# Gating each v block one tile later, and moving the router's keys and exponentials in a hybrid decoder block

## The chip, the cores and the metric

One core of a Trainium2 chip runs the whole kernel in one launch. The metric is the device time of one execution in microseconds (us). TensorE is called PE here, VectorE DVE, ScalarE ACT, GpSimd POOL and SyncE, which only issues transfers, SP.

## What is computed

A decoder block for 256 tokens of width 1024: two gated token mixers (not touched by the change), and then a product-key mixture of 16384 small experts, which is where the change lies. Cut to that part:

```python
def peer(xn, wq, subkeys, u, v):                 # per chunk of 128 tokens
    q = (xc @ wq).reshape(128, 8, 2, 128)        # 8 heads, 2 halves
    sc = einsum('thpd,pkd->thpk', q, subkeys)    # scores against 128 keys a side
    sv, si = top_k(sc, 16)
    cand = sv[:, :, 0, :, None] + sv[:, :, 1, None, :]
    cv, ci = top_k(cand.reshape(128, 8, 256), 16)
    e = i1 * 128 + i2                            # 16 experts per head and token
    g = softmax(cv)
    act = gelu(einsum('td,thkd->thk', xc, u[e]))
    return einsum('thk,thkd->td', g * act, v[e])
```

## The kernel before, in words

The experts are not gathered. All 128 blocks of 128 experts are computed densely for all 256 tokens, and the softmax weights, zero for experts that were not chosen, are multiplied in between. So there are two long runs of tiles:

- The **u stage**: 128 tiles (`u_tile`), each 24 matmuls of 256 columns. Two tiles fill a bank, and ACT evacuates it with a gelu into `big` (`gelu_pair`).
- The **v stage**: 128 tiles (`v_tile`), each 12 matmuls of 512 columns, accumulated in four banks over all tiles. The last two tiles are `last_two`, ordered by output part.

Every 512 KB weight tile is loaded by SP into `raw` (4 slots) and split for exact float32 products: ACT copies it to `hi` (`loop_hi`), DVE subtracts to get `lo` (`loop_lo`). `hi` and `lo` have SPLIT = 3 slots, so `loop_hi` of tile n waits until PE has finished tile n-3. In the v stage the activations in `big` are split the same way into `auxh` (`w_hi`, ACT, line 1224) and `auxl` (`w_lo`, DVE, line 1912), also three slots. PE needs both halves of both before it starts a tile.

The softmax weights reach `big` in two ways. For tokens 0 to 127 PE builds them from one-hot matrices (`g_group`), with `squares_b` and `relu_b` on ACT and `keys_equal`, `rows_a`, `add_parts` and `weigh` on DVE, one group for every two tiles. This lasts from the end of the u stage's first part through the first 62 steps of the v stage. For tokens 128 to 255 POOL scatters the weights into a table in DRAM (`scatter`, one indirect transfer of 128 values each, 128 in all), SP loads the table block by block into `gring` (GRING = 4 slots), and DVE multiplies block m with it (`gate_block(m)`, line 1926). `w_hi_gated(b)` on ACT waits until blocks 0 to b have been gated.

Every engine's order is written out by hand, as loops over 12 tiles. Of one step j of the v stage:

- ACT: (`squares_b` if j is even), `w_hi_gated(j+2)`, (`relu_b` if j is odd), `loop_hi` of tile j+3
- DVE: `w_lo(j+2)`, (even: `add_parts`, `keys_equal`; odd: `weigh`, `rows_a`), `loop_lo` of tile j+3, `gate_block(j+4)`
- PE: (even: `g_group`), `v_tile(j+1)`

The groups' pieces, those in parentheses, end with step 61 (keys after step 55, rows after step 57, ACT's two after step 59).

The router lies inside the first 62 tiles of the u stage. DVE interleaves its pieces with `loop_lo` by hand: `spread(n)` does all `loop_lo` of tiles up to n. Its pieces are `choose_keys` (top 16 of 128, both sides of a head), `choose_pairs(c, n)` (top 16 of 256 for two heads, with a `spread(n-1)` and `spread(n)` ahead of and behind its last two instructions), `from_best`, `numbers`, `weights` and `addresses`. POOL does `pair_sum` and `pick` between its scatters. ACT does three exponentials (`weights_exp`), which need another function table than gelu: one table load before, one after. EXP_AT says at which tiles.

Of the kernel before, what the change touches and what calls it, by code (L numbers as in the profile page):

```python
# [36 lines left out]
NH = 8  # L37
# [6 lines left out]
NBLK = 128  # L44
# [13 lines left out]
N_PRE = 78  # L58
N_ALL = N_PRE + 2 * NBLK
RING = 4  # L60
SPLIT = 3
# [5 lines left out]
HALF = NBLK // 2  # L67
GRING = 4
EARLY = 7
EXP_AT = (4, 18, 50)  # L70


PARAMS = dict(g2=8, qg=64, kgc=64, kgs=128, posk=16, posv=16, w2k=128, w2v=128, subk=256, gw=192)
# [17 lines left out]
def build(nc, x_d, wpre_d, u_d, v_d, par_d, cst_d, kep_d, out_d):  # L91
    with ExitStack() as ctx:
# [157 lines left out]
        def S(name):  # L250
            if name not in N:
                N[name] = sem(name)
            return N[name]
# [664 lines left out]
        def _(act):  # L918
# [274 lines left out]
            def loop_hi(i, n):  # L1193

                act.wait_ge(loaded[splits(n) % RING], i * (16 * (UNROLL // RING)) + 16 * (splits(n) // RING + 1))
                act.wait_ge(tile_used, i * UNROLL + (n - SPLIT + 1))
                act.activation(hi[:, slot(n), :], raw[:, splits(n) % RING, :], ACT.Copy).then_inc(hi_done, 1)  # L1197

            def gelu_pair(i, j, base):

                if (base + j) % 2:
                    act.wait_ge(tile_used, i * UNROLL + (N_PRE + base + j + 1))
                    act.activation(big[:, bass.ds(i * (UNROLL * T) + (base + j - 1) * T, 2 * T)],
                                   u_bank[(base + j) // 2 % 3][:, :], ACT.Gelu_apprx_tanh).then_inc(S("bank45_read"), 1)
# [46 lines left out]
            act.wait_ge(S("h_saved"), 16 * TB)  # L1251
            def weights_exp(z, b, c0, c1):

                j = EXP_AT[z]
                act.preload_act_table_set(LN_EXP)
                loop_hi(0, N_PRE + j + SPLIT)
                act.wait_ge(S("router_d"), z + 1)
                of_heads = gwt[:, c0 * 16:c1 * 16]
                act.activation(of_heads, of_heads, ACT.Exp, scale=rs2[:, b:b + 1]).then_inc(S("router_exp"), 1)
                loop_hi(0, N_PRE + j + 1 + SPLIT)  # L1260
                act.preload_act_table_set(GELU)
                gelu_pair(0, j + 1, 0)

            def u_steps(j0, j1):

                for j in range(j0, j1):
                    u_step(0, j)

            u_steps(0, EXP_AT[0])
            weights_exp(0, 1, NH, NH + 2)  # L1270
            u_steps(EXP_AT[0] + 2, EXP_AT[1])
            weights_exp(1, 1, NH + 2, 2 * NH)
            u_steps(EXP_AT[1] + 2, EXP_AT[2])
            weights_exp(2, 0, 0, NH)
            u_steps(EXP_AT[2] + 2, ROUTER - 2)
            for j in range(ROUTER - 2, ROUTER):
                loop_hi(0, N_PRE + j + SPLIT)
            act.wait_ge(S("bank67_read"), 2)
# [44 lines left out]
        def _(dve):  # L1323
# [339 lines left out]
            def sc_out(j):  # L1663

                dve.wait_ge(S("key_scores"), j + 1)
                dst = sc.rearrange("p (b h s k) -> p h s b k", b=2, h=8, s=2)[:, j]
                dve.tensor_copy(dst, bank[6 + j % 2][:, :].rearrange("p (s b k) -> p s b k", s=2, b=2)).then_inc(S("sc_out"), 1)
# [45 lines left out]
            def spread(upto):  # L1713

                while nxt_tile[0] < upto:
                    loop_lo(0, N_PRE + nxt_tile[0] + SPLIT)
                    nxt_tile[0] += 1

            def choose_keys(c):

                k2 = [slice((2 * c + p_) * 16, (2 * c + p_ + 1) * 16) for p_ in range(2)]
                chains(top16([(sc[:, (2 * c + p_) * P:(2 * c + p_ + 1) * P], tkv[:, k2[p_]], key_at[:, k2[p_]])
                              for p_ in range(2)], P))
# [3 lines left out]
            def keys_ready():  # L1727

                dve.wait_ge(dve_step, own[0])
                dve.memset(smx[:, 0:1], 0.0).then_inc(S("keys_chosen"), 1)  # L1730
# [5 lines left out]
            def choose_pairs(c, tile):  # L1736

                cc = (c, c + 1)
                c16 = [slice(z * 16, z * 16 + 16) for z in cc]
                dve.wait_ge(S("pair_sums"), place(c) + 2)  # L1740
                ops = top16([(stg[cc[x] % 4], cval[:, c16[x]], pair_col[:, c16[x]]) for x in range(2)], 256)
                chains(ops[:-2])
                spread(tile - 1)
                dve.wait_ge(dve_step, own[0])
                for op in ops[-2:]:
                    op().then_inc(S("pairs_chosen"), 1)
                spread(tile)
# [18 lines left out]
            def numbers(c0, c1, tile0, tile1):  # L1766

                of_heads = slice(c0 * 16, c1 * 16)
                of_keys = slice(c0 * 32, c1 * 32)
                dve.wait_ge(S("pairs_chosen"), place(c1 - 1) + 1)  # L1770
                link(dve.tensor_scalar(pair_row[:, of_heads], pair_col[:, of_heads], 4, None, ALU.logical_shift_right))
                link(dve.tensor_scalar(pair_col[:, of_heads], pair_col[:, of_heads], 15, None, ALU.bitwise_and))
                dve.tensor_copy(caf[:, of_heads], pair_row[:, of_heads])
                dve.tensor_copy(cbf[:, of_heads], pair_col[:, of_heads])
                link(dve.tensor_copy(tki[:, of_keys], key_at[:, of_keys]))
                for c in range(c0, c1):
                    if place(c) >= 2:
                        dve.wait_ge(S("key_numbers"), 2 * (place(c) - 1))
                    for side, pl in enumerate((caf, cbf)):
                        dve.tensor_tensor(eq[c % 2][side], places,  # L1780
                                          pl[:, c * 16:c * 16 + 16].unsqueeze(2).broadcast_to([P, 16, 16]),
                                          ALU.is_equal).then_inc(S("placed"), 1)
                    spread(tile0 + ((tile1 - tile0) * (c - c0 + 1)) // (c1 - c0))
                    if c > c0:
                        sum_picked(c - 1)
                sum_picked(c1 - 1)
                dve.wait_ge(S("key_numbers"), 2 * (place(c1 - 1) + 1))
# [16 lines left out]

            keys_ready()
            spread(1)
            sc_out(NH - 1)
            choose_pairs(NH, 4)
            from_best(NH, NH + 2)
            numbers(NH, NH + 2, 4, 6)  # L1810
            weights(0, NH, NH + 2)
            dve.wait_ge(S("cleared"), 16 * 16)
            addresses(NH, NH + 2)
            dve.wait_ge(S("sc_out"), NH)
            choose_keys(2 * NH - 1)
            keys_ready()
            spread(8)
            choose_keys(0)
            spread(9)
            for z in range(3):  # L1820
                choose_pairs(NH + 2 + 2 * z, 12 + 3 * z)
            from_best(NH + 2, 2 * NH)
# [85 lines left out]
            def w_lo(i, b):  # L1908

                s = (V0 + b) % SPLIT  # L1910
                dve.wait_ge(S("whi_done"), i * UNROLL + (b + 1))
                dve.tensor_tensor(auxl[:, s * T:(s + 1) * T], big[:, bass.ds(i * (UNROLL * T) + b * T, T)],  # L1912
                                  auxh[:, s * T:(s + 1) * T].bitcast(F32), ALU.subtract).then_inc(S("wlo_done"), 1)
# [8 lines left out]
            def gate_block(i, m):  # L1922

                dve.wait_ge(gate_in[m % GRING], i * (16 * (UNROLL // GRING)) + 16 * (m // GRING + 1))
                of_block = big[:, bass.ds(i * (UNROLL * T) + (m * T + P), P)]
                dve.tensor_tensor(of_block, of_block, gring[:, m % GRING, :], ALU.mult).then_inc(S("gated"), 1)
# [5 lines left out]
            gate_block(0, 1)  # L1932
            w_lo_tokens(0, 1, "whi_done", 1, "wlo_done")
            gate_block(0, 2)
            gate_block(0, 3)
            w_lo(0, 1)
            dve.wait_ge(S("bank45_read"), NH + NBLK // 2)
            weigh(0, NGRP, GT)
# [3 lines left out]
            def v_step(i, j):  # L1942
                w_lo(i, j + SPLIT - 1)
                loop_lo(i, V0 + j + SPLIT)
                gate_block(i, j + GRING)

            def v_step_g(i, j, keys=True, rows=True):
                g = NGRP + 1 + j // 2
                w_lo(i, j + SPLIT - 1)
                if j % 2 == 0:  # L1950
                    add_parts(i, g, GT)
                    if keys:
                        keys_equal(i, g + 3, GT)
                else:
                    weigh(i, g, GT)
                    if rows:
                        rows_a(i, g + 2, GT)
                loop_lo(i, V0 + j + SPLIT)
                gate_block(i, j + GRING)

            each_tile(dve, HALF - 16, v_step_g)
            for j in range(HALF - 16, HALF - 2):
                v_step_g(0, j, keys=j < HALF - 8, rows=j < HALF - 6)
            each_tile(dve, HALF - 2, lambda i, j: v_step(i, HALF - 2 + j))
            w_lo(0, NBLK - 2)
            loop_lo(0, V0 + NBLK - 1)
            w_lo(0, NBLK - 1)
            dve.wait_ge(S("h_back"), 16 * TB)
            for z, (b, c, w) in enumerate(out_parts_v):
# [6 lines left out]
        def _(pool):  # L1976
# [74 lines left out]
                pair_sum(c)  # L2051
            pick(NH)
            pick(NH + 1)
            pool.wait_ge(S("router"), 1)
            pool.wait_ge(S("chosen"), 1)
            scatter(5)
            pool.wait_ge(S("keys_chosen"), 2)
            pair_sum(2 * NH - 2)
            pair_sum(2 * NH - 1)
            scatter(8)  # L2060
# [143 lines left out]
```

## Time and profile before

| | |
|---|---|
| median of 3 runs | 1025.72 us (1025.67 to 1025.76) |
| the profiled execution's own time | 1025.72 us |
| its span in the profile | 1023.9 us |
| granted TensorE clock | 1.00 |
| PE busy | 1015.5 us, 99% of the span |
| DVE, ACT, POOL busy | 79%, 61%, 32% |
| u stage | about 272 us to 658 us of the span |
| v stage | about 658 us to 1021 us |

The span runs from the first to the last instruction; 1.8 us of the execution lie outside it. In a timeline each row gives the start in us from the span's beginning, the duration, the engine, the line, the operation, and in brackets the engine's idle time ahead of it with what ended that. Instructions of one engine overlap a little: the next may start before the one ahead has written its last element, so what an instruction occupies is the distance between two starts, and what another engine waits for is its end.

### The profile page before, as it was taken

The numbers are of one execution on the slowest core, as the hardware profiler recorded it, in microseconds if no ns is written. First come the engines' busy times: TensorE is split into PE (matmuls) and PEld (weight loads), VectorE is DVE, ScalarE is ACT, GpSimd is POOL, SyncE is SP. The second block draws the span as 40 slices with busy tenths as digits, with TensorE's granted clock in tenths as the row PEclk, the third lists the DMA queues.
The fourth block names the chain that finished last, engine by engine and source line by source line (L and its number), as shares of the span: only waits on it lengthen the run. The fifth ranks groups of instructions, "written<-read, shape, count | busy, mean of one in ns | idle before, by whom it ended". The sixth has DMA issues, their size and how long they took to land.

```text
span 1023.9 us, 21132 instructions
## 1 busy us (share of the span) xinstructions
PE 1015.5 (99%) x6814; PEld 922.0 (90%) x6814; DVE 806.8 (79%) x1631; ACT 629.4 (61%) x1128; POOL 328.6 (32%) x227
## 2 busy tenths in 40 slices
PE   8999999999999999999999999999999999999998
PEld 7798989999999999999999999988888888888887
DVE  6768786778899998996677667799999986666665
ACT  6456776665555444557666777777777765454543
POOL 0010321008268776977777777100000000000000
DMA  8664565556467576667676766566656666666663
GB/s 335 255 217 152 188 201 171 188 177 211 144 173 197 164 196 178 179 185 170 175 172 164 167 171 175 164 214 202 198 196 205 197 236 222 217 216 221 210 222 118
DMA packets 89474, 198.22 MB, mean 194 GB/s; under 512 B 26320, under 2 KB 42832, under 8 KB 89424
## 3 DMA queue, kind: packets, MB, share of 16 engines
q1 hardware_dynamic: 68544, 188.99, 55.7%
q0 software_dynamic: 20736, 8.46, 7.2%
q8 instruction: 26, 0.43, 0.2%
q10 hardware_dynamic: 144, 0.14, 0.1%
q14 instruction: 24, 0.20, 0.1%
HBM read 187.01 MB, written 10.55 MB: 193 GB/s over the span
## 4 chain that ended last, share of the span: by engine, by line
PE 87%; DVE 7%; POOL 3%; issue 1%; DMA 1%; ACT 1%; SPq 0%; ACTq 0%; DVEq 0%
PE bank L886 34%; PE bank L830 9%; PE bank L832 8%; PE bank L831 8%; DVE lo L1686 3%; PE bank L384 2%; PE bank L843 2%; PE bank L385 2%; PE bank L386 2%; PE bank L450 2%; POOL gate_d L2045 2%; PE bank L770 2%; PE bank L454 1%; PE bank L466 1%; PE bank L468 1%
## 5 line engine op out<-in xcount | busy, mean ns | idle before, releaser
L1197 ACT ACTIVATE hi<-raw 128x1024 fp32r<-128x1024 f32 x253 | 268.4, 1061 | 284.5 <-PE bank L832 149.3
L1686 DVE TENSOR_TENSOR lo<-raw,hi 128x1024 fp32r<-128x1024 f32 x253 | 321.1, 1274 | 136.9 <-ACT hi L1197 136.7
L830 PE MATMUL bank<-xhi,hi 128*128 128x256 f32 x1024 | 291.6, 285 | 1.4 <-DVE lo L1686 1.4
L832 PE MATMUL bank<-xhi,lo 128*128 128x256 f32 x1024 | 289.9, 283 | 0.0
L831 PE MATMUL bank<-xlo,hi 128*128 128x256 f32 x1024 | 289.7, 283 | 0.0
L2045 POOL DMA_INDIRECT gate_d<-chosen_w,chosen_at x128 | 232.0, 1812 | 69.1 <-issue 45.7
L830 PEld LDWEIGHTS bank<-xhi,hi 128*128 128x128 f32 x1024 | 196.6, 192 | 1.9 <-issue 1.9
L831 PEld LDWEIGHTS bank<-xlo,hi 128*128 128x128 f32 x1024 | 196.4, 192 | 0.0
L832 PEld LDWEIGHTS bank<-xhi,lo 128*128 128x128 f32 x1024 | 196.3, 192 | 0.0
L886 PE MATMUL bank<-hi,auxh 128*128 128x512 f32 x504 | 157.3, 393 | 0.5 <-DVE auxl L1919 0.4
L886 PE MATMUL bank<-hi,auxl 128*128 128x512 f32 x504 | 155.6, 390 | 0.0
L886 PE MATMUL bank<-lo,auxh 128*128 128x512 f32 x504 | 155.6, 390 | 0.0
L886 PEld LDWEIGHTS bank<-hi,auxl 128*128 128x128 f32 x504 | 94.6, 188 | 20.1
L886 PEld LDWEIGHTS bank<-lo,auxh 128*128 128x128 f32 x504 | 94.6, 188 | 19.9
L1334 DVE TENSOR_TENSOR lo<-raw,hi 128x1024 fp32r<-128x1024 f32 x73 | 90.2, 1244 | 26.5 <-ACT hi L931 26.1
L886 PEld LDWEIGHTS bank<-hi,auxh 128*128 128x128 f32 x504 | 92.2, 188 | 18.4 <-issue 0.5
L931 ACT ACTIVATE hi<-raw 128x1024 fp32r<-128x1024 f32 x73 | 77.1, 1058 | 47.1 <-PE bank L454 19.2
L1212 ACT ACTIVATE oneB<-kep,eT 128x128 fp32r<-128x128 f32 x256 | 81.0, 389 | 0.0
L1912 DVE TENSOR_TENSOR auxl<-big,auxh 128x256 fp32r<-128x256 f32 x127 | 53.5, 421 | 3.9 <-ACT auxh L1224 3.6
L384 PE MATMUL bank<-xhi,hi 128*128 128x256 f32 x192 | 56.2, 293 | 0.0
L385 PE MATMUL bank<-xlo,hi 128*128 128x256 f32 x192 | 54.2, 283 | 0.0
L386 PE MATMUL bank<-xhi,lo 128*128 128x256 f32 x192 | 54.2, 282 | 0.0
(393 smaller groups left out, 1489.4 us busy)
## 6 DMA issues: line engine op xcount, KB each, us to landing
raw<-u_d SPq DMA_DIRECT2D x128, 512.0 KB, 3.4
raw<-v_d SPq DMA_DIRECT2D x128, 512.0 KB, 3.3
raw<-wpre_d SPq DMA_DIRECT2D x70, 512.0 KB, 4.4
gate_d<-big POOLq DMA_DIRECT2D x16, 512.0 KB, 5.4
gring<-gate_d SPq DMA_DIRECT2D x128, 64.0 KB, 3.0
big<-wpre_d SPq DMA_DIRECT2D x8, 512.0 KB, 8.6
gate_d<-chosen_w,chosen_at POOLq DMA_INDIRECT x128
big<-x_d SPq DMA_DIRECT2D x4, 256.0 KB, 4.1
```

Source lines behind the costliest of these rows:

```text
L384: pe.matmul(out, wh, xh, start=(k == 0), stop=False)
L385: pe.matmul(out, wh, xl, start=False, stop=False)
L830: pe.matmul(out, wh, xhi[:, k, :], start=(k == 0), stop=False)
L831: pe.matmul(out, wh, xlo[:, k, :], start=False, stop=False)
L832: m = pe.matmul(out, wl, xhi[:, k, :], start=False, stop=(k == KT - 1))
L886: m = pe.matmul(bank[2 * b + f][:, :], a_, w_[:, s, f * 512:(f + 1) * 512], start=(first and st_ == 0), stop=False, skip_group_check=True)
L931: act.activation(hi[:, slot(n), :], raw[:, splits(n) % RING, :], ACT.Copy).then_inc(hi_done, 1)
L1197: act.activation(hi[:, slot(n), :], raw[:, splits(n) % RING, :], ACT.Copy).then_inc(hi_done, 1)
L1212: m = act.activation(oneB[:, g % 2, t, :], iota, ACT.Square, bias=i2, scale=-1.0)
L1334: dve.tensor_tensor(lo[:, slot(n), :], raw[:, splits(n) % RING, :], hi[:, slot(n), :].bitcast(F32), ALU.subtract).then_inc(lo_done, 1)
L1686: dve.tensor_tensor(lo[:, slot(n), :], raw[:, splits(n) % RING, :], hi[:, slot(n), :].bitcast(F32), ALU.subtract).then_inc(lo_done, 1)
L2045: pool.indirect_dma_start(gate_d, bass.IndirectOffsetOnAxis(chosen_at[:, d:d + 1], 0), chosen_w[:, P + d:P + d + 1], None, compute_op=ALU. ...
```

## The change

Four edits: (1) the three exponentials sit at tiles 8, 20 and 51 instead of 4, 18 and 50, and each is now one piece, table load, exponential, table load, where two `loop_hi` used to lie between. (2) On DVE the choice of keys for head 15 and for the first head of the other token block is made ahead of the first `choose_pairs` instead of behind it, and the `spread` counts follow. (3) POOL waits for those keys before its first scatters and issues 3 there instead of 5. (4) In the v stage `gate_block` handles block j+3 in step j instead of block j+4; one of the four gatings ahead of the loop falls away, and the last step of the loop takes in what was written out after it.

```diff
-EXP_AT = (4, 18, 50)
+EXP_AT = (8, 20, 51)
...
             def weights_exp(z, b, c0, c1):
 
-                j = EXP_AT[z]
                 act.preload_act_table_set(LN_EXP)
-                loop_hi(0, N_PRE + j + SPLIT)
                 act.wait_ge(S("router_d"), z + 1)
                 of_heads = gwt[:, c0 * 16:c1 * 16]
                 act.activation(of_heads, of_heads, ACT.Exp, scale=rs2[:, b:b + 1]).then_inc(S("router_exp"), 1)
-                loop_hi(0, N_PRE + j + 1 + SPLIT)
                 act.preload_act_table_set(GELU)
-                gelu_pair(0, j + 1, 0)
...
-            u_steps(EXP_AT[0] + 2, EXP_AT[1])
+            u_steps(EXP_AT[0], EXP_AT[1])
...
             keys_ready()
             spread(1)
+            choose_keys(0)
             sc_out(NH - 1)
-            choose_pairs(NH, 4)
+            spread(2)
+            dve.wait_ge(S("sc_out"), NH)
+            choose_keys(2 * NH - 1)
+            keys_ready()
+            spread(3)
+            choose_pairs(NH, 6)
             from_best(NH, NH + 2)
-            numbers(NH, NH + 2, 4, 6)
+            numbers(NH, NH + 2, 6, 9)
             weights(0, NH, NH + 2)
             dve.wait_ge(S("cleared"), 16 * 16)
             addresses(NH, NH + 2)
-            dve.wait_ge(S("sc_out"), NH)
-            choose_keys(2 * NH - 1)
-            keys_ready()
-            spread(8)
-            choose_keys(0)
-            spread(9)
             for z in range(3):
                 choose_pairs(NH + 2 + 2 * z, 12 + 3 * z)
...
             gate_block(0, 2)
-            gate_block(0, 3)
             w_lo(0, 1)
...
                 w_lo(i, j + SPLIT - 1)
                 loop_lo(i, V0 + j + SPLIT)
-                gate_block(i, j + GRING)
+                gate_block(i, j + SPLIT)
...
                 loop_lo(i, V0 + j + SPLIT)
-                gate_block(i, j + GRING)
+                gate_block(i, j + SPLIT)
...
-            each_tile(dve, HALF - 2, lambda i, j: v_step(i, HALF - 2 + j))
-            w_lo(0, NBLK - 2)
-            loop_lo(0, V0 + NBLK - 1)
+            each_tile(dve, HALF - 1, lambda i, j: v_step(i, HALF - 2 + j))
             w_lo(0, NBLK - 1)
...
             pick(NH + 1)
+            pool.wait_ge(S("keys_chosen"), 2)
             pool.wait_ge(S("router"), 1)
             pool.wait_ge(S("chosen"), 1)
-            scatter(5)
-            pool.wait_ge(S("keys_chosen"), 2)
+            scatter(3)
             pair_sum(2 * NH - 2)
```

## Rows read from the trace of the kernel before

**Rows 1.** The page's first part: engine, busy us, share of the span, instructions.

```profile
PE 1015.5 (99%) x6814; PEld 922.0 (90%) x6814; DVE 806.8 (79%) x1631; ACT 629.4 (61%) x1128; POOL 328.6 (32%) x227
```

**Rows 2.** Waits of PE, 272 to 1024 us: sum, times, longest.

```profile
PE bank L830 <- DVE lo L1686: 1.4, 3, 0.6
```

**Rows 3.** Chain that ended last: start, us, piece; the v stage and its end.

```profile
832.49 5.53 PE bank L886 x24
838.42 176.88 PE bank L886 x780
...
1015.30 5.45 PE bank L901 x24
```

**Rows 4.** Timeline of DVE at the start of the v stage.

```profile
657.55 0.49 DVE L1926 TENSOR_TENSOR big<-big,gring 128x128 f32<-128x128 f32 x2
658.22 0.29 DVE L1919 TENSOR_TENSOR auxl<-big,auxh 128x128 fp32r<-128x128 f32 x1 [0.17 <-ACT auxh L1235]
...
661.56 0.43 DVE L1912 TENSOR_TENSOR auxl<-big,auxh 128x256 fp32r<-128x256 f32 x1 [0.24 <-ACT auxh L1224]
661.90 0.69 DVE L1864 TENSOR_REDUCE gsum<-bank 128x256 f32<-128x512 f32 x1
662.50 0.41 DVE L1848 TENSOR_TENSOR same<-kep,eT 128x256 f32<-128x256 f32 x1
662.84 1.22 DVE L1686 TENSOR_TENSOR lo<-raw,hi 128x1024 fp32r<-128x1024 f32 x1
663.97 0.28 DVE L1926 TENSOR_TENSOR big<-big,gring 128x128 f32 x1
664.17 0.42 DVE L1912 TENSOR_TENSOR auxl<-big,auxh 128x256 fp32r<-128x256 f32 x1
664.51 0.42 DVE L1871 TENSOR_TENSOR big<-gsum,big 128x256 f32 x1
664.85 0.69 DVE L1856 TENSOR_TENSOR oneA<-same,gw 128x512 fp32r<-128x512 f32 x1
665.45 1.22 DVE L1686 TENSOR_TENSOR lo<-raw,hi 128x1024 fp32r<-128x1024 f32 x1
```

**Rows 5.** Timeline of ACT at the start of the v stage.

```profile
655.50 0.63 ACT L1218 ACTIVATE oneB<-oneB 128x512 fp32r<-128x512 f32 x1
656.04 0.29 ACT L1235 ACTIVATE auxh<-big 128x128 fp32r<-128x128 f32 x1
657.87 0.31 ACT L1235 ACTIVATE auxh<-big 128x128 fp32r<-128x128 f32 x1 [1.54 <-DVE big L1926]
...
661.00 0.41 ACT L1224 ACTIVATE auxh<-big 128x256 fp32r x1
661.31 1.04 ACT L1197 ACTIVATE hi<-raw 128x1024 fp32r<-128x1024 f32 x1
...
664.42 1.26 ACT L1212 ACTIVATE oneB<-kep,eT 128x128 fp32r<-128x128 f32 x4
```

**Rows 6.** Timeline of ACT in the router's first part.

```profile
283.57 1.28 ACT L1255 ACT_TABLE_LOAD   x1
284.89 1.06 ACT L1197 ACTIVATE hi<-raw 128x1024 fp32r<-128x1024 f32 x1
...
294.50 0.58 ACT L1203 ACTIVATE big<-bank 128x512 f32<-128x512 f32 x1
296.41 1.06 ACT L1197 ACTIVATE hi<-raw 128x1024 fp32r<-128x1024 f32 x1 [1.33 <-PE bank L832]
```

**Rows 7.** Timeline of DVE in the router's first part.

```profile
276.39 0.75 DVE L1700 MAX8 big<-big 128x8 f32<-128x256 f32 x2 [0.49 <-POOL big L2025]
...
279.29 2.34 DVE L1686 TENSOR_TENSOR lo<-raw,hi 128x1024 fp32r<-128x1024 f32 x2
...
290.51 1.46 DVE L1764 TENSOR_REDUCE big<-big 128x16 f32<-128x256 f32 x4
...
292.91 0.48 DVE L1700 MAX8 big<-big 128x8 f32<-128x128 f32 x2
```

More of the change, by code:

```diff
@@ L1270, in _ @@
             weights_exp(0, 1, NH, NH + 2)
-            u_steps(EXP_AT[0] + 2, EXP_AT[1])
+            u_steps(EXP_AT[0], EXP_AT[1])
             weights_exp(1, 1, NH + 2, 2 * NH)
-            u_steps(EXP_AT[1] + 2, EXP_AT[2])
+            u_steps(EXP_AT[1], EXP_AT[2])
             weights_exp(2, 0, 0, NH)
-            u_steps(EXP_AT[2] + 2, ROUTER - 2)
+            u_steps(EXP_AT[2], ROUTER - 2)
             for j in range(ROUTER - 2, ROUTER):
```

## The prediction

> **What bounds the kernel now.** I read the page's busy times first. PE is busy for 1015.5 of 1023.9 us [rows 1], so an edit off PE can win next to nothing, and the question is only whether it makes PE wait. Then the waits of PE over the u and v stages: the one repeated wait is for `loop_lo`, three times, 1.4 us in all [rows 2]. That is about all that a better order in the u stage could give back. Third the chain that ended last: through the v stage it is PE alone. It repeats every 838.42 - 832.49 = 5.93 us for two tiles and one group, and then runs 780 matmuls, 65 tiles, in 176.88 us, 2.72 us a tile [rows 3]. Last the timelines of DVE and ACT in the v stage, because that is where the change puts a new dependency inside every tile. The reader is to see there how much of the 5.93 and the 2.72 us the two engines need, and what they now wait for: before the change each of them waits only for PE's pace, and the spare time is small.
>
> **The v stage: what moves.** Before, step j gates block j+4, and ACT needs that block in step j+2. Now step j gates block j+3, the last thing DVE does in the step, and ACT needs it at once, in step j+1, for `w_hi(j+3)`. Behind that instruction on ACT stand `relu_b` (odd steps) and `loop_hi` of tile j+4; for `w_hi` waits `w_lo(j+3)`, the first thing in DVE's next step, and for `loop_hi` waits `loop_lo(j+4)`, after which DVE gates block j+4. So a ring closes that goes round once per tile: `w_hi`, `loop_hi`, `loop_lo`, `gate_block`, `w_hi`. PE is not in it. Before the change the same ring had two tiles to go round in. The ring's length has to be compared with PE's time per tile.
>
> What each piece occupies, start to start on DVE [rows 4]: `w_lo` 0.34, `add_parts` 0.60, `keys_equal` 0.34, `loop_lo` 1.13, `gate_block` 0.20 (it ends 0.29 after its start: two together take 0.49), `weigh` 0.34, `rows_a` 0.60. These sum to 5.22 us for an even and an odd step, under PE's 5.93, as long as DVE never waits. On ACT [rows 5]: `w_hi` 0.31 with its result after 0.40 (661.00 to 661.41), `relu_b` 0.54 (655.50 to 656.04), `squares_b` 1.26; `loop_hi` ends 1.06 after its start [rows 6].
>
> The handovers are not free. DVE to ACT: the first of two gatings that start at 657.55 ends at 657.84, and ACT starts at 657.87 [rows 4, 5], 0.03. ACT to DVE: 657.87 + 0.31 = 658.18 to 658.22, 0.04 [rows 5, 4]. The dearest that I find is 661.41 to 661.56, 0.15, behind `squares_b`, which overlaps it. I take 0.03 to 0.04, since in the new ring ACT waits with an empty pipe, as at 657.87; 0.15 bounds it from above.
>
> *Odd step*, from the start of `w_hi` at 0: `relu_b` 0.31, `loop_hi` 0.85 to 1.91, so `loop_lo` can start at 1.94. DVE meanwhile has `w_lo` at 0.44, `weigh` 0.78, `rows_a` 1.12 and is free at 1.72, so ACT is the later. `gate_block` 3.07, ends 3.36, next `w_hi` 3.39. `squares_b` stands ahead of that one, but runs at the latest from 1.91 to 3.17 and is covered.
> *Even step*: `w_lo` 0.44, `add_parts` 0.78, `keys_equal` 1.38, `loop_lo` 1.72 (`loop_hi` is done at 0.31 + 1.06 = 1.37, so DVE is the later), `gate_block` 2.85, ends 3.14, next `w_hi` 3.17.
> *Sum*: 3.39 + 3.17 = 6.56 us a pair against 5.93, 0.63 too long.
>
> *First half.* Step 0 of DVE starts 0.20 earlier for the gating left out, so its gating starts at 663.77 instead of 663.97, and `w_hi(3)` runs at 664.09, `w_hi(4)` 3.39 later at 667.48, `w_lo(4)` is done at 667.48 + 0.44 + 0.42 = 668.34. PE starts tile 3 at 838.42 - 29 x 5.927 = 666.5 and tile 4 2.77 later, at 669.3. So the lead is 1.0 us, eaten within two pairs. From there to tile 64 are 30 pairs: 30 x 0.63 = 18.9. The last steps drop `keys_equal` three times (3 x 0.34) and `relu_b` once (0.5), together 1.5. That leaves 18.9 - 1.5 - 1.0 = **16.4 us**.
>
> *Second half*, tiles 65 to 126, without group work: 0.31 + 1.06 + 0.03 + 1.13 + 0.29 + 0.03 = 2.85 us a tile against 2.72, so 62 x 0.13 = **8.0 us**. The difference is a small one of two larger numbers: 0.05 us of error is 3 us of the sum.
>
> *Tail.* Before, both last tiles lie ready when PE starts their 24 matmuls, 5.45 us [rows 3], 0.227 each. Now `w_lo(127)` is done one ring, 2.85 us, after `w_lo(126)`. PE does 3 matmuls and waits; 21 are left: 2.85 + 21 x 0.227 = 7.62 instead of 5.45, **2.2 us**.
>
> SP is passed by nothing that matters: it waits for the gating of block j+3 right behind `loop_lo` of that tile, in the same step, and the gate block it then loads is used four steps later; before it was three.
>
> *Bounds.* With 0.15 for the two handovers DVE to ACT of a pair the pair costs 0.24 more and a tile 0.12 more: 30 x 0.24 + 62 x 0.12 = 14.6 us on top. From below, pieces that overlap 0.15 better over a pair and 0.13 over a tile take 4.5 and 8 us off.
>
> [...]
>
> **The u stage.** The DVE work of the router is the same; two choices of keys move ahead of the first pair choice. The exponential on ACT is one piece now: table load 1.28 [rows 6], exponential about 0.3 (a 128x128 operation takes 0.29 [rows 5], and this one is smaller), table load 1.28. At tile 8 ACT is free at 294.50 + 0.58 = 295.1 [rows 6] and can take `loop_hi` of the next tile at 298.0 instead of 296.41. DVE's `numbers` now includes the `loop_lo` of that tile and stands until 299.1. Behind it on DVE: `loop_lo` 1.13, then the sums, weights and addresses (290.51 to 292.91, 2.40), then the first part of the next pair choice (276.39 to 279.29, 2.90) [rows 7], and only then the next `loop_lo`, at 305.5, done at 306.7. PE wants it for the tile that starts three tiles of 2.88 (284.89 to 296.41 are four [rows 6]) behind 296.41, at 305.05. That is a new stall of 1.7 us. In exchange the earlier late `loop_lo` (up to 0.6) goes. The other two exponentials make `loop_hi` late by the same 1.6 us, or 1.0 where no gelu stands ahead, within the two tiles, 5.76 us, that `hi` is ahead. POOL has two scatters fewer ahead of its pair sums, so the router does not end later. Net **+1.1 us**; bounds: -1.4 (all waits gone) to +3 (the held time counts twice).
>
> By the Trainium skill (page "ScalarE: Activation LUTs", section "What ACT_TABLE_LOAD costs") a switch of tables costs about 2.66 us, a load of 1.28 and a drain of 1.38. The trace has the load at 1.28 and the next ACTIVATE 0.04 us behind its end [rows 6], so the drain does not appear here. By the page the piece at tile 8 would hold 2.8 us more, and the sum would be 30.5 instead of 27.7.
>
> **Sum.** 16.4 + 8.0 + 2.2 + 1.1 = 27.7 us. The profiled execution took 1025.72 us, 1.8 us more than its span, and is equal to the median of the runs, so the forecast is 1025.7 + 27.7 = **1053.4 us**, 2.7% slower.
>
> **The rivals.**
> (A) *The ring binds in the first half only.* If it is 2.72 us or less a tile, the 8.0 us vanish, and with them little else: 1045.4. For it: the margin is only 0.13. Against: every piece is a row. Chance 0.08.
> (B) *Handovers cost 0.15.* 1053.4 + 14.6 = 1068. For it: the row at 661.56; against: the row at 657.87. Chance 0.04.
> (C) *Not slower: the gating is early enough after all.* If ACT found the block gated when it came to `w_hi`, the v stage would keep PE's pace, and what is left is the u stage: all of its waits gone at best, 1025.7 - 1.4 = 1024.3, or 1.1 to 3 us above 1025.7. It decides if the pair's ring is under 5.93 us, 0.63 less than the sum, and the tile's under 2.72. For it: DVE's own work is only 5.22 us a pair. Against: in odd steps ACT has done `w_hi` as soon as `loop_hi` ended, at 661.31 + 1.04 = 662.35 [rows 5], well ahead of DVE's gating of that step at 663.97 [rows 4], which the new order forbids. Chance 0.05, of which 0.02 under -0.2%.
> (D) *A table load costs more than its row when two stand almost back to back.* If each took twice its 1.28, the held piece would grow by 2.6 and the forecast with it, 1056.0. For it: before, `loop_hi` lay between the loads. Against: 284.89, 0.04 behind the end of one [rows 6]. The Trainium skill's page "ScalarE: Activation LUTs" has the rule behind it, told above. Chance 0.04.
>
> **How the numbers follow.** My case has 0.79, the rivals 0.21. Under 0.2% (2 us) a measurement of this kernel can't tell a change. The range reaches down to (A) with a shorter pair, 1041, and up to near (B), 1067; it holds my case, (A), (D) and part of (B). Slower: 0.79 + 0.08 + 0.04 + 0.04 = 0.95; (C) gives 0.03 within 0.2% and 0.02 faster.
>
> **What would show it.** In the profile after: DVE's `w_lo` waits for ACT's `w_hi` in nearly every tile, about 0.2 us a time, and ACT's `w_hi` waits for DVE's line of `gate_block`, which it never did in the loop; PE waits for `auxl` in every tile from about tile 6; pairs repeat at 6.56 us and tiles of the second half at 2.85; the last tile makes PE wait 2.2 us. In the u stage one PE wait of about 1.7 us near 305 us. The prediction is wrong if ACT never waits for the gating, or if the pair's period stays at 5.93.

## The result and the profile after

| | before | after |
|---|---|---|
| median of 4 runs, side by side | 1025.70 us (1025.45 to 1025.76) | 1072.59 us (1070.92 to 1073.77) |
| ratio, with its 95% interval | | 1.0457 (1.0438 to 1.0474) |
| profiled execution, its span | 1025.72, 1023.9 us | 1071.63, 1069.6 us |
| granted TensorE clock | 1.00 | 0.998 |

The change makes the kernel 46.9 us slower. The forecast was 27.7 us slower, in a range from 1041 to 1067 us; the measured time lies 5.6 us above that range. The page of the kernel after, its busy times and then three of its costliest groups:

```profile
PE 1047.1 (98%) x6814; PEld 913.8 (85%) x6814; DVE 812.1 (76%) x1631; ACT 629.8 (59%) x1128; POOL 332.5 (31%) x227
...
L1224 ACT ACTIVATE auxh<-big 128x256 fp32r (+1 forms) x127 | 53.0, 418 | 175.5 <-DVE big L1922 175.5
...
L886 PEld LDWEIGHTS bank<-hi,auxh 128*128 128x128 f32 x504 | 85.1, 188 | 46.3 <-DVE auxl L1908 33.1
L1908 DVE TENSOR_TENSOR auxl<-big,auxh 128x256 fp32r<-128x256 f32 x127 | 54.0, 425 | 83.8 <-ACT auxh L1224 83.8
```

The same 6814 matmuls take longer, and PE still shows 98% of the span [rows 1]: its ends are modelled, so a PE that is fed late looks busy. The late food shows elsewhere. `w_hi` (line 1224) waits for the gating (line 1922 now) 175.5 us in all, `w_lo` (line 1908) for `w_hi` 83.8 us, and PE's weight load for `w_lo` 33.1 us.

The ring at work, DVE and then ACT in the first half of the v stage:

```profile
760.91 0.43 DVE L1908 TENSOR_TENSOR auxl<-big,auxh 128x256 fp32r<-128x256 f32 x1 [0.69 <-ACT auxh L1224]
761.25 0.68 DVE L1860 TENSOR_REDUCE gsum<-bank 128x256 f32<-128x512 f32 x1
...
762.18 1.22 DVE L1682 TENSOR_TENSOR lo<-raw,hi 128x1024 fp32r<-128x1024 f32 x1
763.32 0.28 DVE L1922 TENSOR_TENSOR big<-big,gring 128x128 f32 x1
764.29 0.42 DVE L1908 TENSOR_TENSOR auxl<-big,auxh 128x256 fp32r<-128x256 f32 x1 [0.68 <-ACT auxh L1224]
...
765.65 1.23 DVE L1682 TENSOR_TENSOR lo<-raw,hi 128x1024 fp32r<-128x1024 f32 x1
```

```profile
760.35 0.42 ACT L1224 ACTIVATE auxh<-big 128x256 fp32r x1 [0.42 <-DVE big L1922]
...
763.73 0.42 ACT L1224 ACTIVATE auxh<-big 128x256 fp32r x1 [2.01 <-DVE big L1922]
764.05 0.61 ACT L1218 ACTIVATE oneB<-oneB 128x512 fp32r<-128x512 f32 x1
764.57 1.04 ACT L1197 ACTIVATE hi<-raw 128x1024 fp32r<-128x1024 f32 x1
...
767.21 0.42 ACT L1224 ACTIVATE auxh<-big 128x256 fp32r x1 [0.42 <-DVE big L1922]
```

From one `w_hi` to the next but one it is 767.21 - 760.35 = 6.86 us, a pair, where 6.56 was forecast. Three handovers are dear. The gating ends at 763.32 + 0.28 = 763.60 and `w_hi` starts 0.13 later; that happens twice a pair. `w_hi` ends at 764.15 and `w_lo` starts 0.14 later. It does that in odd steps too, but there `loop_lo` waits for `loop_hi` anyway, so it counts only in even ones, where DVE is the later. The fourth is cheap: `loop_hi` ends at 765.61, `loop_lo` starts 0.04 later.

The second half, ACT:

```profile
942.49 0.42 ACT L1224 ACTIVATE auxh<-big 128x256 fp32r x1 [1.58 <-DVE big L1922]
...
948.41 0.42 ACT L1224 ACTIVATE auxh<-big 128x256 fp32r x1 [1.58 <-DVE big L1922]
```

Two tiles in 5.92 us are 2.96 a tile (2.95 on average over this half), with one dear handover in the ring, from the gating to `w_hi`. PE at the places that split the span, the v stage's first group, its tile 64, and the end:

```profile
663.32 0.56 PE L843 MATMUL bank<-oneA,oneB 128*128 128x128 f32 x4
...
875.61 0.73 PE L886 MATMUL bank<-hi,auxh 128*128 128x512 f32 x2
...
1058.50 0.47 PE L901 MATMUL bank<-hi,auxh 128*128 128x512 f32 x1
...
1061.37 0.47 PE L901 MATMUL bank<-hi,auxh 128*128 128x512 f32 x1 [1.93 <-DVE auxl L1908]
...
1066.00 0.39 PE L901 MATMUL bank<-hi,auxl 128*128 128x512 f32 x1
```

In the kernel before, the same group starts at 660.06, tile 64 at 838.42 + 3 x 2.721 = 846.58, tile 126 at 1015.14 and the last matmul at 1020.35. This gives the whole account:

| stretch | before | after | measured | forecast |
|---|---|---|---|---|
| to the v stage's first group | 660.06 | 663.32 | +3.3 | +1.1 |
| first half, to tile 64 | 186.52 | 212.29 | +25.8 | +16.4 |
| second half, tiles 64 to 125 | 168.56 | 182.89 | +14.3 | +8.0 |
| tail, the last two tiles | 5.21 | 7.50 | +2.3 | +2.2 |
| sum | | | +45.7 | +27.7 |

The profiled execution took 1071.63 us, 1.0 us less than the median of the four timed ones, so this account falls short of 46.9. Experiment 6 shows what such differences are made of.

The waits of PE from 272 us on (sum, times, longest):

```profile
PE bank L843 <- issue: 9.4, 27, 0.4
PE bank L830 <- DVE lo L1682: 2.3, 2, 1.9
PE bank L901 <- DVE auxl L1908: 1.9, 1, 1.9
PE bank L830 <- ACT hi L1197: 1.2, 1, 1.2
```

The last of these, at 358.69 us, is put down to `hi` (ACT's copy of the tile); experiment 5 reads it as one for `lo`. In the u stage the waits are 2.3 + 1.2 = 3.5 us against 1.4 [rows 2]. The new one was forecast at 305 us. Here it is, on ACT, DVE and PE:

```profile
295.01 1.28 ACT L1254 ACT_TABLE_LOAD   x1
296.31 0.32 ACT L1257 ACTIVATE big<-big 128x32 f32<-128x32 f32 x1
296.65 1.28 ACT L1258 ACT_TABLE_LOAD   x1
297.94 1.06 ACT L1197 ACTIVATE hi<-raw 128x1024 fp32r<-128x1024 f32 x1
```

```profile
305.40 2.35 DVE L1682 TENSOR_TENSOR lo<-raw,hi 128x1024 fp32r<-128x1024 f32 x2
```

```profile
306.75 0.55 PE L830 MATMUL bank<-xhi,hi 128*128 128x256 f32 x1 [1.89 <-DVE lo L1682]
```

Each lies within 0.1 us of its forecast (ACT free 295.1, `loop_hi` 298.0, `loop_lo` 305.5), and the wait is 1.89 us for 1.7. The matmuls behind it, 0.21 us apart instead of 0.12, are what was not foreseen; experiment 6 is about them.

### The profile page after: what moved, and what is told of

It reads as the page before. It is cut to its first block, busy times and chain, and to the rows that moved or that the text cites. A ratio compares the mean times of both kernels' runs of the same rounds, so it can differ in the third digit from the quotient of the medians.

```text
span 1069.6 us, 21135 instructions
## 1 busy us (share of the span) xinstructions
PE 1047.1 (98%) x6814; PEld 913.8 (85%) x6814; DVE 812.1 (76%) x1631; ACT 629.8 (59%) x1128; POOL 332.5 (31%) x227
## 4 chain that ended last, share of the span: by engine, by line
PE 57%; DVE 15%; issue 14%; ACT 11%; DVEq 1%; ACTq 1%; DMA 0%
PE bank L830 10%; PE bank L832 10%; PE bank L831 10%; ACT hi L1197 7%; DVE lo L1682 6%; DVE big L1922 3%; ACT auxh L1224 3%; PE bank L384 2%; PE bank L385 2%; PE bank L386 2%; PE bank L450 2%; PE bank L770 2%; DVE gsum L1860 2%; DVE oneA L1852 2%; PE bank L454 1%
## 5 line engine op out<-in xcount | busy, mean ns | idle before, releaser
L832 PE MATMUL bank<-xhi,lo 128*128 128x256 f32 x1024 | 290.6, 284 | 0.0
L2038 POOL DMA_INDIRECT gate_d<-chosen_w,chosen_at x128 | 236.2, 1845 | 73.7 <-issue 48.2
L886 PE MATMUL bank<-hi,auxh 128*128 128x512 f32 x504 | 168.3, 415 | 1.8 <-DVE auxl L1915 0.4
L1224 ACT ACTIVATE auxh<-big 128x256 fp32r (+1 forms) x127 | 53.0, 418 | 175.5 <-DVE big L1922 175.5
L886 PEld LDWEIGHTS bank<-hi,auxh 128*128 128x128 f32 x504 | 85.1, 188 | 46.3 <-DVE auxl L1908 33.1
L1908 DVE TENSOR_TENSOR auxl<-big,auxh 128x256 fp32r<-128x256 f32 x127 | 54.0, 425 | 83.8 <-ACT auxh L1224 83.8
```

Source lines behind the costliest of these rows:

```text
L832: m = pe.matmul(out, wl, xhi[:, k, :], start=False, stop=(k == KT - 1))
L886: m = pe.matmul(bank[2 * b + f][:, :], a_, w_[:, s, f * 512:(f + 1) * 512], start=(first and st_ == 0), stop=False, skip_group_check=True)
L1224: act.activation(auxh[:, s * T:(s + 1) * T], big[:, bass.ds(i * (UNROLL * T) + b * T, T)], ACT.Copy).then_inc(S("whi_done"), 1)
L2038: pool.indirect_dma_start(gate_d, bass.IndirectOffsetOnAxis(chosen_at[:, d:d + 1], 0), chosen_w[:, P + d:P + d + 1], None, compute_op=ALU. ...
```

## Experiments

All times are device microseconds, all ratios are to the kernel before, run on the same chip in turn.

**1. Which part of the change costs.** `gates_only` is the kernel before with edit 4 alone, the gating of block j+3 in step j; `router_only` is the kernel before with edits 1 to 3 alone. Together they make up the diff of the change.

> The kernel before with edit 4 alone (gate block j+3 in step j). Ring theory: the v stage carries nearly all of the loss; the two parts add, so this one takes the changed kernel's 1072.6 us less the 1.5 us by which its v stage starts later, about 1071. Rival (the router edits and the gating make each other worse, for instance through the clock after PE's stall): clearly under 1065.

Measured: 1069.38 us (1068.07 to 1070.17), ratio 1.0425 (1.0408 to 1.0443).

> The kernel before with edits 1 to 3 alone. Theory: one PE wait of 1.9 us for a late loop_lo near 305 us and a few us of half clock behind it, less the waits that fall away: v stage starts 1.5 us later, total about 1027.2 us. Rival: the router edits are worth several us of the loss, total over 1030.

Measured: 1028.42 us (1026.11 to 1029.14), ratio 1.0016 (1.0007 to 1.0026).

So 43.3 us of the 46.9 are the gating and 2.3 the router. The first came out 1.6 us under its forecast and the second 1.2 us over. The start of the v stage, forecast 1.5 us later, is 1.3 us later in the trace of `router_only` (661.34 against 660.06) and 3.3 us in that of the kernel after; the difference is the clock (experiment 6). Its mean was 0.998 in five of the ten executions of `router_only`, and 1.000 in the others, the profiled one among them. PE's waits in `gates_only`:

```profile
PE bank L843 <- issue: 9.4, 27, 0.4
PE bank L901 <- DVE auxl L1912: 1.9, 1, 1.9
PE bank L830 <- DVE lo L1686: 1.4, 3, 0.6
```

The v stage has the waits of the kernel after, 9.4 and 1.9, and the u stage the 1.4 of the kernel before.

**2. Is it the ring?** `gate_first` keeps the whole change and puts the gating ahead of `loop_lo`, in `v_step` and in `v_step_g`. The 1.13 us of `loop_lo` no longer lie inside the ring.

```diff
-                loop_lo(i, V0 + j + SPLIT)
                 gate_block(i, j + SPLIT)
+                loop_lo(i, V0 + j + SPLIT)
```

> The changed kernel, but gate_block(j+3) stands ahead of loop_lo in step j. Same number of steps of lead, same instructions; only the 1.14 us of loop_lo leave the way from w_hi to the next gating. Ring theory: the ring falls to about 5.2 us a pair and under 2.7 us a tile, below PE's 5.93 and 2.72, so PE sets the pace again and only the router's part stays: 1027 to 1029 us. Rival (what costs is that a block is gated one step later, wherever in the step): stays over 1060.

Measured: 1026.66 us (1026.20 to 1029.03), ratio 1.0012 (1.0002 to 1.0021). ACT in it:

```profile
760.15 0.42 ACT L1224 ACTIVATE auxh<-big 128x256 fp32r x1 [0.69 <-DVE big L1922]
...
761.61 1.07 ACT L1197 ACTIVATE hi<-raw 128x1024 fp32r<-128x1024 f32 x1 [0.51 <-PE bank L886]
```

`w_hi` still waits for the gating, but now `loop_hi` behind it waits for PE: the ring is shorter than PE's pace, and the wait costs nothing. All of the v stage's loss is gone with two lines swapped: from its first group to PE's last matmul it takes 360.29 us (663.38 to 1023.67), as in the kernel before (660.06 to 1020.35). Gating one block less ahead is thus harmless by itself; that the long `loop_lo` lies ahead of the gating is what costs.

**3. Why is the ring longer than its pieces?** The loops of ACT and DVE run over twelve tiles at a time with a counter in a register, so `w_hi`, `w_lo` and `gate_block` find their part of `big` at an address worked out from it. `flat_static` writes these loops out, so that every address and every count waited for is a constant. The work and its order stay the same.

```diff
+        def flat(eng, count, body):
+            for j in range(count):
+                body(j // UNROLL, j % UNROLL)
...
-            each_tile(dve, HALF - 16, v_step_g)
+            flat(dve, HALF - 16, v_step_g)
```

(and the same for the second half, and twice for ACT)

> The changed kernel with the v stage's loops of ACT and DVE written out, so that every address and every wait value there is a constant. Handover theory: a wait passes in 0.03 us to an instruction with constants and in 0.13 us to w_hi and w_lo inside the loop, which read big at an address made from the loop's counter. Pairs fall from 6.86 to 6.56 us, tiles from 2.95 to 2.86: 24 x 0.30 + 6 x 0.2 + 60 x 0.095 = 14.1 us less, about 1058.5 us. Rival (the loss beyond my forecast comes from PE's restarts or its clock after each wait): no change, 1072. Rival (the loop's branch costs it): 10 loop turns, a gain of 1 us at most.

Measured: 1057.95 us (1055.14 to 1059.44), ratio 1.0308 (1.0288 to 1.0328). ACT in it:

```profile
755.62 0.42 ACT L1229 ACTIVATE auxh<-big 128x256 fp32r<-128x256 f32 x1 [0.33 <-DVE big L1927]
758.80 0.42 ACT L1229 ACTIVATE auxh<-big 128x256 fp32r<-128x256 f32 x1 [1.82 <-DVE big L1927]
...
762.18 0.42 ACT L1229 ACTIVATE auxh<-big 128x256 fp32r<-128x256 f32 x1 [0.33 <-DVE big L1927]
```

The pair takes 762.18 - 755.62 = 6.56 us, what was forecast for the kernel after. In the second half a tile takes 2.86 us. About 14.6 us of the change's loss hang on the loop. That this equals the forecast's upper bound for dear handovers is partly luck: the bound has two handovers a pair at 0.12 us more each, the traces have three at 0.10. The row's form tells the two apart: with a constant address the input's shape stands behind the arrow, with one from a register it doesn't.

**4. The address or the wait?** The loop puts a register into both, the address and the count that is waited for. `flat_addr` and `flat_wait` were to bring back one each, by wrapping the written-out steps of `flat_static` in a hardware loop of one turn and adding its counter to the address of `big`, or to the counts.

```diff
+            with eng.Fori(0, 1) as z:
+                zero[0] = z
...
-                act.activation(auxh[:, s * T:(s + 1) * T], big[:, bass.ds(i * (UNROLL * T) + b * T, T)],
+                act.activation(auxh[:, s * T:(s + 1) * T], big[:, bass.ds(zero[0] * T + (i * (UNROLL * T) + b * T), T)],
```

> As flat_static, with no loop turns and constant wait values, but w_hi, w_lo and gate_block read big at an address made from a register that holds zero. If the register in the address is what makes a handover 0.13 instead of 0.03 us: pairs of 6.86 and tiles of 2.95 us come back, about 1072 us (a little more than the changed kernel's loss, as no step is left that has constants). If the wait's register value or the loop is the cause: stays at flat_static's 1058.

Measured: 1058.16 us (1054.83 to 1059.02), ratio 1.0313 (1.0295 to 1.0332).

> As flat_static, constant addresses, but the waits of w_hi, w_lo and gate_block compare with a value made from a register. If the address is the cause: 1058 as flat_static, w_lo still 0.03 us behind w_hi's end. If the register in the wait is the cause: about 1072.

Measured: 1057.78 us (1056.43 to 1058.98), ratio 1.0303 (1.0283 to 1.0322).

Neither tells anything: the counter of a loop of one turn was folded into a constant, and the row in `flat_addr` shows it, with the shape behind the arrow:

```profile
L1233 ACT ACTIVATE auxh<-big 128x256 fp32r<-128x256 f32 x127 | 53.1, 418 | 161.8 <-DVE big L1931 161.8
```

In `flat_wait` no register instruction is left ahead of the waits either. They are two more runs of `flat_static`. `reg_addr` and `reg_wait` do it with a real register, set to 0 ahead of the steps; `zero` is its value. The first adds it to the address in `w_hi`, `w_lo` and `gate_block` (but for the last gating), the second to the counts that these wait for.

```diff
+            regs = nc.alloc_registers(...)
+            nc.regs_mov(regs, 0)
+            zero[0] = nc.snap(regs, min_val=0, max_val=1)
...
-                act.activation(..., big[:, bass.ds(i * (UNROLL * T) + b * T, T)],
+                act.activation(..., big[:, bass.ds(zero[0] + (i * (UNROLL * T) + b * T), T)],      # reg_addr
...
-                act.wait_ge(S("gated"), i * UNROLL + (b + 1))
+                act.wait_ge(S("gated"), zero[0] + (i * UNROLL + b + 1))                            # reg_wait
```

> flat_static again, but w_hi, w_lo and gate_block really read big at an address from a register (it holds zero; in flat_addr the compiler turned it into a constant, since its loop ran once). In the listing of the instructions a register address puts a separate sequencer instruction ahead of the ACTIVATE or TENSOR_TENSOR, and the wait is on that one. If that is the 0.10 us: handovers to w_hi and w_lo take 0.13 to 0.14, pairs 6.86 and tiles 2.95, about 1072 us. Rival (the wait's register value, or the loop): 1058.

Measured: 1070.84 us (1070.64 to 1073.92), ratio 1.0444 (1.0422 to 1.0467).

> flat_static again, constant addresses, and the waits of w_hi, w_lo and gate_block compare with a value from a register. The listing has a register instruction ahead of each, but the wait stays on the ACTIVATE or TENSOR_TENSOR itself. If the separate instruction that carries the wait is the cause: 1058, handovers 0.03. Rival (register values in waits): 1072.

Measured: 1056.82 us (1056.23 to 1057.33), ratio 1.0298 (1.0280 to 1.0317).

ACT in `reg_addr`, and then in `reg_wait`, two `w_hi` a pair apart:

```profile
754.70 0.42 ACT L1234 ACTIVATE auxh<-big 128x256 fp32r x1 [2.01 <-DVE big L1932]
...
761.55 0.42 ACT L1234 ACTIVATE auxh<-big 128x256 fp32r x1 [2.02 <-DVE big L1932]
```

```profile
752.01 0.42 ACT L1234 ACTIVATE auxh<-big 128x256 fp32r<-128x256 f32 x1 [1.81 <-DVE big L1932]
...
758.57 0.42 ACT L1234 ACTIVATE auxh<-big 128x256 fp32r<-128x256 f32 x1 [1.81 <-DVE big L1932]
```

6.85 and 6.56 us. The address alone brings the pair's whole 0.30 us back, without any loop, and 12.9 of the 14.6 us of time; the register in the wait costs nothing that can be measured. The listing of ACT's instructions shows what differs (its line, what it waits for). In `reg_addr`:

```
L1234 ISA [waits gated]
L1234 ACTIVATE auxh<-big 128x256
```

In `reg_wait`:

```
L1239 REGISTER_ALU
L1234 ACTIVATE auxh<-big 128x256 [waits gated]
```

With a register in the address an instruction of its own precedes the ACTIVATE, and the wait stands on that one; only when it is released does the ACTIVATE follow. The kernel after has the same pair. With a register in the count the arithmetic is done ahead, and the wait stays on the ACTIVATE. The chain that ended last shows where the 0.10 us go (start, us, piece; ACTq is the sequencer of ACT, which hands the engine its instructions, and "issue" is time in which the engine waits for nothing that the profile shows). In `reg_addr`:

```profile
754.37 0.21 DVE big L1932
754.58 0.02 issue
754.60 0.05 ACTq L1234
754.65 0.05 issue
754.70 0.43 ACT auxh L1234
```

The gating is done, the instruction that forms the address takes 0.05 us, and `w_hi` starts 0.05 us behind it. In `reg_wait` the same place has 0.02 us of issue between the gating (to 751.99) and `w_hi` (from 752.01), and nothing else. On DVE it is alike: in `reg_addr` DVE's sequencer takes 0.06 us from 755.15, and `w_lo` starts another 0.05 us later, at 755.25. The extra instruction costs only where the engine stands idle and waits. In the kernel after, DVE's for `gate_block` runs at 761.76, while DVE is still busy, and the gating starts at 763.32, 0.08 us before the `loop_lo` ahead of it ends, without a delay. The Trainium skill (page "Perfetto Trace Analysis", section "Identifying Dependency Chains") says that an instruction that waits for several engines may have EventSemaphore instructions inserted ahead of it that carry waits; here an instruction of another kind, made for the address, carries even a single wait.

**5. Can the waits of the u stage be had back?** `router_lo9_early` is `router_only` with the late `loop_lo` ahead of the next pair choice. `spread_mended` is the kernel before with two more `spread` calls at its late places.

```diff
-            numbers(NH, NH + 2, 6, 9)
+            numbers(NH, NH + 2, 6, 8)
...
             addresses(NH, NH + 2)
+            spread(10)
```

```diff
+            spread(7)
             choose_keys(2 * NH - 1)
...
+            spread(27)
             for c in range(1, NH):
```

> router_only, but loop_lo of tiles 8 to 9 stands right behind the addresses, ahead of the next choice of pairs. Theory: PE's 1.9 us wait near 305 us and the half clock behind it go, about 3.4 us less than router_only, so 1025 us, level with the kernel before or 0.1% under it. Rival (the two table loads in one piece are what delays PE, through loop_hi): the wait stays.

Measured: 1025.29 us (1024.90 to 1026.99), ratio 0.9993 (0.9984 to 1.0002).

> The kernel before with nothing of the change, and two loop_lo in the router drawn ahead by a few DVE instructions (tile 6 ahead of the choice of keys for head 15, tile 26 ahead of the seven choices of keys). Theory: PE's three waits for loop_lo, 1.4 us in all and as much again lost as PE restarts, fall away; 1024 to 1025 us, a ratio near 0.999. Rival: the waits are as long elsewhere, no change.

Measured: 1026.02 us (1025.19 to 1027.99), ratio 1.0000 (0.9991 to 1.0009). 

In the first the 1.9 us wait is gone, and with it the router's loss; but PE, DVE and ACT in it show another near 355 us:

```profile
355.27 0.36 PE L830 MATMUL bank<-xhi,hi 128*128 128x256 f32 x1 [1.27 <-ACT hi L1197]
```

```profile
353.92 1.20 DVE L1682 TENSOR_TENSOR lo<-raw,hi 128x1024 fp32r<-128x1024 f32 x1
```

```profile
354.09 1.06 ACT L1197 ACTIVATE hi<-raw 128x1024 fp32r<-128x1024 f32 x1 [1.33 <-PE bank L832]
```

The label names `hi`, which ended at 355.15. But ACT copies tiles ahead of PE's need, and what PE starts 0.15 us behind is the end of `loop_lo`, 355.12, as it does in the kernel before (354.99, PE at 355.14) and after (358.54, PE at 358.69). I read all of them as waits for `loop_lo`. In the kernel before PE arrives there at 354.56 and waits 0.58; here it arrives at 354.00, half a microsecond earlier, and finds `loop_lo` started at 353.92 instead of 353.79. In `spread_mended` that place is free of waits, and PE stands at the next one:

```profile
358.14 0.36 PE L830 MATMUL bank<-xhi,hi 128*128 128x256 f32 x1 [1.18 <-ACT hi L1197]
```

There the kernel before waits 0.37 until 358.62. So DVE's own work for the router sets when these `loop_lo` come, and a PE that arrives earlier waits longer. PE comes to the v stage's first group at 659.79 us in `router_lo9_early` and at 659.54 in `spread_mended`, instead of 660.06: 0.3 and 0.5 us are won, less than the times can tell. The forecast for `spread_mended`, that all three waits fall away, missed. No version here beats the kernel before by more than its interval.

**6. The clock behind the wait.** Two kernels with the same wait of 1.9 us, the one after and `router_only`, each 307 to 310 us. The columns are the stretch and its length, the busy time and count of PE, PEld, DVE, ACT and POOL, PE's granted clock, the DMA share and GB/s:

```profile
307.00:310.00 3.00, 3.00 (x15) 3.00 (x16) 3.00 (x8) 0.00 (x0) 2.70 (x2) 0.50 0.75 209
```

```profile
307.00:310.00 3.00, 3.00 (x27) 3.00 (x27) 3.00 (x8) 0.05 (x1) 2.69 (x2) 1.00 0.72 206
```

At half the clock, 1.2 instead of 2.4 GHz, 15 matmuls pass instead of 27. PE came out of a wait of 1.89 us in both. The half clock lasts from about 306.8 to 310.2 us. Ten executions of `gate_first` give the price: six at a mean clock of 1.000 took 1026.20 to 1026.68 us, and four at 0.998 took 1028.52 to 1029.03, about 2.3 us more. The times alone aren't proof, since executions of the kernel before spread from 1024.72 to 1028.03 us with a mean clock of 0.999 or 1.000, and one of `router_only` took 1028.52 at 1.000. The traces agree with the price: the v stage's first group starts at 663.38 us in the profiled execution of `gate_first`, which has the same stretch of half clock, and at 661.34 in that of `router_only`, 2.0 us earlier.

Of these, 1.5 us are lost when the next late tile begins its wait, at 357.44 us in the kernel after and at 355.93 in `router_only`. There it waits 1.25 us instead of 0.48, since DVE's `loop_lo` is late by more than PE. DVE falls behind further at two `loop_lo`, which take 3.65 us from 337.27 in the kernel after and 2.91 us from 335.75 in `router_only`. Why they take longer isn't settled.

The same happens behind the wait of 1.9 us at the last tile. In the kernel after PE passes that place at full clock, but in `gates_only` it does not:

```profile
1058.60:1061.90 3.30, 3.30 (x10) 2.56 (x9) 1.29 (x2) 0.00 (x0) 0.00 (x0) 0.50 0.21 79
```

From the end of that wait to the last matmul it takes 6.26 us there (1057.48 to 1063.74), and 4.63 in the kernel after (1061.37 to 1066.00), 1.6 us less. So the 43.3 us of `gates_only` hold some of this, and so does the distance between the executions of the kernel after: two at a mean clock of 0.998 took 1070.92 and 1071.63 us, three at 0.997 took 1072.34 to 1073.77. What decides whether the clock falls isn't settled: one kernel shows both.

## Why the prediction was wrong

*The ring.* Its members, that it closes once per tile and that PE isn't in it were as forecast, and `gate_first` shows it by taking one member out. The direction was right too.

*The step that failed is "The handovers are not free".* It took 0.03 to 0.04 us from the row at 657.87 and put the 0.15 from 661.41 to 661.56 [rows 4, 5] down to `squares_b`. The first is of straight-line code with constant addresses, its form `128x128 fp32r<-128x128 f32`; the second lies inside the loop, and was the right row. The row at 661.00 even shows the other form, `128x256 fp32r` with no input shape [rows 5]. The handovers in the ring are 0.13 and 0.14, for a wait stands on an instruction of the sequencer that forms the address, 0.05 us, with another 0.05 behind it (experiment 4). That alone makes the pair 6.56 + 3 x 0.10 = 6.86 and the tile 2.85 + 0.10 = 2.95, both as measured.

*First half, 16.4 forecast, 25.8 measured.* From `w_hi(3)` on, 23 pairs took 6.86 (23 x 0.30 = 6.9 more than forecast). Then DVE's steps are written out and ACT's are not yet, and four pairs took 6.75:

```profile
832.23 0.42 ACT L1224 ACTIVATE auxh<-big 128x256 fp32r x1 [1.90 <-DVE big L1922]
...
838.98 0.42 ACT L1224 ACTIVATE auxh<-big 128x256 fp32r x1 [1.90 <-DVE big L1922]
```

That is one dear handover fewer, an experiment that the kernel makes on its own, and 4 x 0.19 = 0.8. The last three took 19.1 us for 18.2 forecast, 0.9: the same two handovers, and the dropped `relu_b` gave back 0.2 instead of 0.5. The lead was 0.5 us instead of 1.0, since `w_lo(4)` came that much later. The sum is 9.1 of the 9.4 us; 0.3 is open.

*Second half, 8.0 forecast, 14.3 measured.* 62 x (2.95 - 2.72) = 14.3. The forecast's own warning, that 0.05 us of error is 3 us of the sum, held: it was 0.10 us.

*Tail.* 2.2 forecast, 2.3 measured; the wait at 1061.37 is the one named. That it is so close holds for this execution, in which the clock did not fall there; where it falls, 1.6 us come on top.

*The u stage, 1.1 forecast, 3.3 measured.* The stall, its place and its length were near, and at full clock, as in the trace of `router_only`, the sum is 1.3 us. Put at nothing was TensorE's clock behind the stall, which takes the sum past the forecast's own bound of 3: the half clock costs 1.5 us, and PE then waits at 358.69 for 1.25 us, instead of 0.58 for the same `loop_lo` before (0.48 in `router_only`). Of the three late `loop_lo` of before one went, and the other two stayed, one of them longer.

*The rivals.* (B), handovers of 0.15, had a chance of 0.04 and was nearest: it gives 1068, and the u stage's 2.2 us more make 1070.2 of the measured 1072.6. It has the right mechanism for the handovers to `w_hi`; it left the one from `w_hi` to `w_lo` at 0.04 us, where 0.14 was measured, and part of its nearness is that the one error offsets the other. (A) fell, the ring binds in both halves. (C) fell: DVE's own 5.22 us a pair were not the point, as ACT waits for the gating in every tile. (D) fell on the rows at 295.01 to 297.94: two loads and the exponential take 2.93 us, 1.28 each and 0.02 behind a load. The Trainium skill (page "ScalarE: Activation LUTs", section "What ACT_TABLE_LOAD costs") would have 2.66 us a switch; the trace disagrees here too.

*The range.* It ended at 1067, just short of (B). With one row of 0.03 and one of 0.15 for the same thing, and 30 pairs and 62 tiles to multiply them by, it should have held (B) in full, together with the u stage's own upper bound of 3 us. Even that would have ended at about 1070, under the 1072.6 measured, as the third dear handover of a pair and the clock were in no bound.

## What to carry to other kernels

Take the cost of a handover from rows of the same form as the code you cost, a register or a constant in the address, and of a ring count how many such handovers it has: 0.10 us in a ring that binds at every tile was some 14 us of 1072. When work that another engine waits for is moved nearer to its use, look at what lies ahead of it in the same step; a short instruction behind a long one takes the long one into the ring, and swapping the two gave 46 us back. A removed wait of the bottleneck engine is a gain only if the next late piece isn't right behind it.

## What the runs showed of the hardware

- An instruction of ACT or DVE whose address comes from a register, and for which the engine stands idle, starts 0.13 to 0.14 us after the one that it waits for has ended, against 0.03 to 0.04 with a constant address. Its wait stands on an instruction of the sequencer ahead of it, which takes 0.05 us (0.06 on DVE), and the engine starts another 0.05 us behind that (`reg_addr`). Where the engine is still busy, the extra instruction is hidden. A register in the count of the wait costs nothing that these runs can tell (1056.82 against 1057.95 us).
- After a wait of PE of 1.9 us the clock was granted at 0.50 for some 3.4 us in some executions of a kernel and at 1.00 in others. It cost about 2 us in the u stage and 1.6 us at the last tile.
- A load of ACT's function table takes 1.28 us, and the next ACTIVATE starts 0.02 us behind it; load, exponential of 128x32 and load take 2.93 us together.
- A hardware loop of one turn left no register behind in the program (`flat_addr`, `flat_wait`).
